# Down-projection weights laid out in runs of four rows per partition, and every fourth column for gate and up

**Profiler page.** How to read it: one execution, slowest core, us unless ns; L and a number is a source line. 1 busy time by engine, 2 the same in 40 slices (tenths; PEclk the granted TensorE clock), 3 DMA queues, 4 the chain that set the end, 5 groups by cost and what they waited for, 6 DMA issues and landing times.

```text
span 1306.9 us, 20846 instructions
## 1 busy us (share of the span) xinstructions
PE 906.0 (69%) x8853; PEld 608.7 (47%) x8853; DVE 351.4 (27%) x829; ACT 347.6 (27%) x756; POOL 13.7 (1%) x29
## 2 busy tenths in 40 slices
PE   7988986475566566575879779856665567465576
PEld 5987854242333333243669657533333244232345
DVE  5756431010101111011664564110111111010125
ACT  6654331010001001011765654200100110110026
POOL 1000000000000000000000000000000000000000
PEclk9989999787889788788989889987887888887898
DMA  9833689999999999999974336899999999999981
GB/s 352 298 135 129 244 358 422 419 418 424 421 420 419 421 421 423 421 418 395 361 244 153 121 129 253 342 422 423 421 419 422 420 422 418 422 419 422 423 344 48
DMA packets 82770, 457.50 MB, mean 350 GB/s; under 512 B 9320, under 2 KB 11904, under 8 KB 66304
## 3 DMA queue, kind: packets, MB, share of 16 engines
q1 hardware_dynamic: 79920, 453.37, 85.9%
q10 hardware_dynamic: 2768, 2.88, 0.8%
HBM read 455.19 MB, written 1.05 MB: 349 GB/s over the span
## 4 chain that ended last, share of the span: by engine, by line
PE 44%; DMA 40%; DVE 5%; ACT 4%; SPq 3%; issue 3%; DVEq 0%; ACTq 0%
DMA ring<-in_moe_w_up_dram 35%; PE pb L1596 11%; PE pb L1360 8%; PE pb L1340 7%; PE pb L1567 4%; PE pb L1614 4%; PE acc L1379 3%; PE acc L1623 3%; SPq L433 3%; DMA ring<-in_ple_w_gate_dram 2%; DMA ring<-in_moe_w_down_dram 2%; PE pb L1601 1%; DVE w_lo L403 1%; DVE hT_lo L928 1%; DVE work L1146 1%
## 5 line engine op out<-in xcount | busy, mean ns | idle before, releaser
L1596 PE MATMUL pb<-ring,work 128*32 128x256 f32 x3968 | 288.2, 454 | 241.8 <-DMA ring<-in_moe_w_up_dram 241.1
L1596 PEld LDWEIGHTS pb<-ring,work 128*32 128x32 f32 x3968 | 158.2, 130 | 366.0 <-issue 321.9
L1146 DVE TENSOR_TENSOR work<-work,pb 128x128 f32<-128x128 f32 x64 | 18.4, 288 | 506.3 <-ACT work L775 506.3
L775 ACT ACTIVATE work<-pb 128x128 f32<-128x128 f32 x64 | 17.8, 278 | 481.8 <-PE pb L1596 481.8
L1614 PE MATMUL pb<-ring,work 128*32 128x256 f32 x2048 | 123.8, 382 | 26.9 <-ACT work L777 26.9
L403 DVE TENSOR_TENSOR w_lo<-ring,w_hi 128x512 fp32r<-128x512 f32 x176 | 114.6, 690 | 64.9 <-ACT w_hi L394 61.5
L394 ACT ACTIVATE w_hi<-ring 128x512 fp32r<-128x512 f32 x176 | 104.4, 631 | 89.0 <-PE pb L1340 39.5
L1151 DVE COPY work<-pb 32x256 f32<-32x256 f32 x128 | 54.3, 424 | 180.2 <-PE pb L1614 179.4
L1614 PEld LDWEIGHTS pb<-ring,work 128*32 128x32 f32 x2048 | 63.0, 109 | 69.0 <-ACT work L777 26.8
L782 ACT ACTIVATE work<-pb 32x256 f32<-32x256 f32 x128 | 47.8, 373 | 136.2 <-PE pb L1614 134.7
L1567 PEld LDWEIGHTS pb<-work,hn 128*128 128x128 f32 x512 | 62.5, 201 | 18.9 <-issue 17.4
(11 more groups left out here) (231 smaller groups left out, 952.2 us busy)
## 6 DMA issues: line engine op xcount, KB each, us to landing
ring<-in_moe_w_down_dram SPq DMA_DIRECT2D x64, 2048.0 KB, 28.8
ring<-in_moe_w_gate_dram SPq DMA_DIRECT2D x62, 2048.0 KB, 30.7
ring<-in_moe_w_up_dram SPq DMA_DIRECT2D x62, 2048.0 KB, 30.3
ring<-in_a_w_in_dram SPq DMA_DIRECT2D x7, 2048.0 KB, 16.9
ring<-in_ple_w_gate_dram SPq DMA_DIRECT2D x4, 2048.0 KB, 17.4
ring<-in_w_kv_dram SPq DMA_DIRECT2D x4, 2048.0 KB, 25.5
ring<-in_a_w_o_dram SPq DMA_DIRECT2D x2, 2048.0 KB, 18.8
parked<-in_moe_w_gate_dram SPq DMA_DIRECT2D x2, 2048.0 KB, 13.0
```

The lines of the kernel that those rows point to most:

```text
L1596: last = pe.matmul(pb[SLOTS * g:SLOTS * g + SLOTS, 2, 0:256], xg[:, c, at:at + SLOTS], both[:, :, cut:cut + P], start=c == 0, stop=c == NC ...
```

**Starting point.**

| what | value |
|---|---|
| time, median of 3 | 1311.25 us (1307.86 to 1313.56) |
| profiled execution, its own time | 1308.72 us |
| its span in the trace | 1306.9 us |
| mean granted TensorE clock | 0.886 |
| PE busy / DVE busy / ACT busy | 906.0 / 351.4 / 347.6 us |
| DMA | 457.50 MB in 82770 packets, mean 350 GB/s |

**Computes.**

```python
def expert_block(args):
    tok, e = args
    xb = t[tok]                                        # t: (256, 1024)
    hid = jax.nn.silu(xb @ w_gate[e]) * (xb @ w_up[e]) # w_gate, w_up: (1024, 512)
    return hid @ w_down[e]                             # w_down: (512, 1024)
...
y = y.reshape(n_pad, D_) * buf_w[:, None].astype(y.dtype)
out = jnp.zeros_like(t).at[buf_tok].add(y)
```

**Modification.** A down block was laid out with row c*128 + p on partition p, four separate rows of 4 KB. It is now laid out with rows 4p to 4p+3 on partition p, one run of 16 KB. The transposed hidden units must then stand on the partitions in the same order, so column group g of the first product takes hidden units g, g+4, g+8, ... instead of 128 consecutive ones.

```diff
@@ -426,11 +426,9 @@
                 if kind < 2:
                     w = (moe_w_gate, moe_w_up)[kind]
                     src = w[layer][i * BODY_E + e].rearrange("(p c) n -> p (c n)", c=NC)
-                    dst = ring[:, s, :]
                 else:
-                    src = moe_w_down[layer][i * BODY_E + e].rearrange("(c p) n -> p c n", p=P)
-                    dst = ring[:, s, :].rearrange("p (c n) -> p c n", c=4)
-                sp.dma_start(dst, src).then_inc(moe_landed[layer][s], 16)
+                    src = moe_w_down[layer][i * BODY_E + e].rearrange("(p c) n -> p (c n)", c=D_EXPERT // P)
+                sp.dma_start(ring[:, s, :], src).then_inc(moe_landed[layer][s], 16)
@@ -1592,9 +1590,9 @@
                         for g in range(COLS):
-                            cut = BANK * c + P * g
+                            units = slice(BANK * c + g, BANK * c + BANK, COLS)
                             last = pe.matmul(pb[SLOTS * g:SLOTS * g + SLOTS, 2, 0:256],
-                                             xg[:, c, at:at + SLOTS], both[:, :, cut:cut + P],
+                                             xg[:, c, at:at + SLOTS], both[:, :, units],
                                              start=c == 0, stop=c == NC - 1, tile_position=(0, SLOTS * g))
```

**Outcome.** Run time went up by 1.0%.

The changed kernel took 1324.71 us (median of 5, 1322.08 to 1325.93) against 1311.43 us (median of 5): ratio 1.010, 95% interval 1.0082 to 1.0118. It is 13.3 us slower. The forecast was 1303 us, with a range from 1284 to 1328: the time lies in the range, but the forecast was of a faster kernel.

The account below looks back on a forecast made before the run. The prediction took the DMA queue to bound both MoE stretches, with TensorE busy some 60%. Larger packets counted -8 us and the strided read nothing: 1311 - 8 = 1303 us, range 1284 to 1328.

Parts of the forecast that it names:

- worth 12 us: Both MoE stretches, some 800 us: 16 KB down packets make an expert's transfer 1.5% shorter, about 427 GB/s, -12 us.
- two thirds: Share of the -12 us for packets that was counted, -8 us, as the two windows' difference may have other causes.
- the 8 us of the sum: The packet gain as counted in the forecast: 1311 - 8 = 1303 us.
- 6 us to spare per expert: Middle of MoE: TensorE needs 8.9 us per expert against 14.9 of DMA; 12.6 with a doubled first product, still hidden.
- the way to about 1630 us: First product loses its four-way overlap on strided reads: an expert takes 19.9 us, 5.0 more for each of 64.
- a few microseconds: Cost of a first product twice as long behind the last load of each layer; +0 to +5 us put on this side.
- the likeliest case: For the strided first product it counted no added time, leaving only the -8 us for packets.

**Why the prediction was wrong.**

The forecast was a kernel 8 us faster than before; it is 13.3 us slower, 1324.71 us against 1311.43. The main cause of the 13.3 us is the 16-byte stride with which the first product of each expert now reads gate and up: that product takes 7.43 us instead of 3.66. With the stride alone (the down blocks in rows of 4 KB as before) the kernel took 1336.85 us against 1312.52, 24.3 us more; with the large packets alone (the first product reading 128 consecutive hidden units as before) 1301.48 us, 11.0 us less; the two add up to the measured result, to the tenth by luck. The longer product is hidden while the DMA queue is the limit and is paid for where each layer's stretch of experts begins and ends.

- *The DMA queue bounds MoE, and larger packets raise its rate from 421 to about 427 GB/s, worth 12 us, of which two thirds were counted.* The mechanism held and the rate was met: 427 GB/s in the trace, 11.0 us less with the packets alone by the medians. The ratio of that run, 0.9931 with an interval of 0.9908 to 0.9954, is 6 to 12 us and doesn't tell the 8 us of the sum from the full 12; in its trace the two stretches up to expert 29 are 5.8 and 7.6 us shorter than before. In "DMA: Bandwidth & Descriptors", section "Where 436 GB/s comes from", the Trainium skill gives 435.2 GB/s as the ceiling of the ports on the SBUF side; the queue's 426 to 428 GB/s, the means of stretches of 100 us and more in the runs with large packets, stay below it.
- *TensorE has 6 us to spare per expert, so that even a first product of twice the length would hide in the middle.* Right: TensorE's time in the first product grew by 175 us, and the time from the first product of a layer to that of expert 29 got shorter all the same, by 2.3 and 3.8 us. A first product of four times the length, named as the way to about 1630 us, didn't occur.
- *A doubled product costs "a few microseconds" behind the last load of each layer, 0 to 5 us for the whole kernel, and nothing in the likeliest case.* This is the step that failed, twice. The doubling was left out of the likeliest case though no row spoke for either outcome, and it occurred. And its price was put far too low. From expert 29 on (of 0 to 31), TensorE hardly waits for weights any more (1.3 and 1.4 us before, not at all after), and its chain goes through the first products of two more experts. Two experts in each of two layers, at the 3.66 us that the prediction itself had for a doubling, are 14.6 us and not 0 to 5. Measured from expert 29 to the scatter it is 25.1 us before and 33.3 after, 8.2 us more in one layer and 8.4 in the other. When the last four experts of each layer (8 of 64) were laid out and read as before, the kernel took 1310.03 us instead of 1324.7.
- *Left out: the head of each stretch.* The ring of weight slots is full when a layer's experts begin, so the first refill waits for the first product. It went out 7.7 us after that product's start instead of 3.9, the queue idled for the difference, and a stretch that is bound by the queue doesn't catch up: 3.5 and 3.8 us by the traces of the whole change and of the packets alone. No run changed the head by itself. With the last four experts of each layer as before, the kernel was still 8.6 us slower than with the packets alone, of which the packets of these experts explain about 1.4; the other 7 fit the two heads.

The full sum by these terms: -11.0 for packets (from the times), +16.6 for two tails and +7.3 for two heads (from single traces), 12.9 us in all, against 13.3 measured.

One small thing stays open. Between the two MoE stretches the trace shows 203.4 us after and 199.1 before; in two more runs with strided tails it was 203.7 and 203.2, in three whose tail had no stride or one of 8 bytes it was 200.9 to 201.6. Some 2 us may hang on the tail there. The granted clock from 660 to 720 us was 0.94 before and 0.89 after, but it was 0.91 both with the stride alone (203.7 us) and with the last experts as before (200.9 us), so it doesn't explain the 2 us by itself; the order of the loads may have a part, which no run shows.

What the strided read itself is limited by was taken up with two single runs. With the four column groups reading from different blocks the product stayed at 7.43 us; with a stride of 8 bytes instead of 16 it fell to 3.83 us, and the kernel took 1301.88 us. The Trainium skill, in "Advanced Engine Details and Errata", section "SBUF Cachelines", tells of lines of 16 bytes that need at least two hits each for full speed. By that rule every read of the changed kernel opens a new line, and a stride of two float32 leaves just two hits per line; both runs agree with it, but for the 0.17 us that the step of 8 bytes costs. That it is this mechanism, and not another that depends on the width of the step in the same way, the runs don't show.

**What to carry to other kernels.**

An engine that idles for 40% of a stretch isn't free all through it: here work added to it hid in the middle, but was paid for where the bounding queue starts (full buffers wait for the first release) and behind its last transfers. Count the instances of the added work at those two places per stretch before calling it hidden. And when a layout can be changed on either side of a product, look at the width of the step: for this product (float32, four column groups side by side) a step of 8 bytes in the moving operand cost 5% (3.83 us against 3.66), one of 16 bytes doubled the time (7.43).

**What the runs showed of the hardware.**

The time of the strided product doesn't follow TensorE's clock. The kernel before, after a wait of 5.84 us for a block, ran an expert's first product at a mean granted clock of 0.54:

```profile
443.57 6.55 PE L1596 MATMUL pb<-ring,work 128*32 128x256 f32 x64 [5.84 <-DMA ring<-in_moe_w_up_dram]
```

```profile
core 0: us, PE busy (x) PEld busy (x) DVE busy (x) ACT busy (x) POOL busy (x), PEclk, DMA share, GB/s
...
443.60:450.00 6.40, 6.40 (x64) 3.30 (x64) 0.00 (x0) 0.00 (x0) 0.00 (x0) 0.54 1.04 431
```

That is 6.55 us against 3.66 at full clock. The kernel after, in the two halves of one first product that started at 505.28 us behind a wait of 3.33:

```profile
core 0: us, PE busy (x) PEld busy (x) DVE busy (x) ACT busy (x) POOL busy (x), PEclk, DMA share, GB/s
...
505.30:509.00 3.70, 3.70 (x36) 1.47 (x40) 0.00 (x0) 0.00 (x0) 0.00 (x0) 0.55 1.01 430
509.00:512.70 3.70, 3.70 (x36) 0.98 (x28) 0.00 (x0) 0.00 (x0) 0.00 (x0) 0.98 1.00 421
```

Both rows hold 36 matmul instructions in 3.70 us, at a clock of 0.55 (mostly the lower level of 1.2 GHz) and of 0.98 (nearly all at 2.4 GHz); the product has 64, and those under way at the cut stand in both rows. The whole product took 7.46 us, against 7.43 at full clock. So with a step of 16 bytes the pace was the same at both levels; this is also why a product of twice the length took little more than the old one wherever that one had run at the lower clock.

The granted clock's mean over the kernel rose from 0.886 to 0.95, while TensorE's longest wait for an up block fell from 12.4 to 5.2 us. With the large packets alone, where it still waited up to 12.3 us, the mean stayed at 0.885. A higher clock and a busier engine went with a slower kernel.
